# High-part products of a slab moved into the norm loop ahead of the last feed-forward

## The chip, the cores and the metric

The kernel runs on one core of a Trainium2 chip. The metric is device time in microseconds (us) of one execution, as the median of several; the profile is that of one execution, whose span runs from its first to its last instruction.

## The reference, cut to what matters

Two transformer blocks over 256 tokens of width 1024 run one after the other in float32. The place of the change is the end of the second, which has 16 more meta tokens in front:

```python
def _rmsnorm(x, g):
    y = x * lax.rsqrt(jnp.mean(x * x, axis=-1, keepdims=True) + EPS)
    return y * g
...
        mix = (gate_sb * (sb @ w_sb_out[l]) + gate_gla * (o @ w_gla_out[l])) @ w_o[l]
        h = h + _rmsnorm(mix, norm_mix_post[l])

        hn = _rmsnorm(h, norm_ffn_pre[l])
        up = hn @ w_ffn_up[l]                       # 1024 x 2816
        act = jax.nn.gelu(_causal_dwconv(up, conv_w[l], conv_b[l]), approximate=True)
        ffn = (act * (hn @ w_ffn_gate[l])) @ w_ffn_down[l]
        h = h + _rmsnorm(ffn, norm_ffn_post[l])
    return h[:, N_META:]
```

## The kernel before

**Layout.** Activations lie with the 1024 features in eight chunks `c` of 128 partitions and the tokens along the free dimension (columns LEAD = 14 to T2 = 272: 258 of them for the convolved half, 256 for the other). `h2` is the residual `h`, `xT` the projection `mix`, `sq` a ring of four buffers for squares.

**Products in high and low parts.** Each float32 operand is split in two: a high part in a rounded format (`w_h`, `xh`) and the rest (`w_l`, `xl`). A product is three: w_h x xh (line 620), w_h x xl (621) and w_l x xh (626). Weights come in slabs of 1024 x 256 (128 columns of `up` and 128 of `gate`) through two `raw` buffers: SyncE loads one when the low part of the slab two before is done (semaphore `w_lo`), ScalarE copies it to `w_h` when TensorE has done the slab two before (`w_hi`), VectorE subtracts to `w_l` (`w_lo`). Each slab is 48 products: two halves q (PSUM banks) x eight chunks k x three terms. The last feed-forward has 22 such slabs (m7 is its first one's number), and then the down projection.

**The norm ahead of it.** The factor of the norm isn't applied before the product: `xh` and `xl` hold h times the gain, and VectorE multiplies by `rstd` when it takes the result out of PSUM. So the products need only `h2`, while the sum of squares (TensorE with a matrix of ones, `sum_squares`, line 654, bank 7) runs beside.

**The loop over eight chunks** is written out on each engine; semaphores alone set the order. VectorE (`add_normed`, 2341) scales chunk c of the projection into `g_tmp` (2347); for odd c it adds it to `h2` (2351), for even c GpSimd does (`add_even`, 2581). GpSimd then makes the even high parts (`gains`, 2382), ScalarE the odd ones (1307) and all squares (1308, in `squares`). VectorE also makes the low part of chunk c - 2 inside the loop (`stream_low`, 1719), and afterwards the low part of the second slab (`low(M_GLO + 9)`) and the reciprocal of the root. TensorE does the sum of squares of chunk c and turns `h2` to token order by two transposes (`h_turn`, 996, banks 4, 5, 6 and 3); ScalarE copies the four turned pieces to `h_tok` (`take_h`, 1494). Then `ffn(2, ...)` begins: for each slab the high terms of half 0, its low terms, then half 1 (`up`); the second slab waits until all of `h_tok` is copied, as it uses banks 2 and 3.

**The feed-forward step** of slab f: VectorE takes the halves from PSUM (`f_a` 2016, `f_u` 2021), ScalarE makes c1 (1445), then the copy to `w_h` of slab f + 2 (1448), VectorE c2 (2024), c3 (2029) and the subtraction to `w_l` (2033), ScalarE the GELU (1452), GpSimd the product and the split of the hidden values (2460 to 2464).

Of the kernel before, what the change touches and what calls it, by code (L numbers as in the profile page):

```python
# [129 lines left out]
def build(nc, A, out):  # L130
    ctx = ExitStack()
    with ctx:
# [475 lines left out]
        def _(pe):  # L608
# [384 lines left out]
            def h_turn(c):  # L993

                for tb in range(2):
                    last = nc.tensor.transpose(bank[H_BANK[tb, c // 4]][:, 128 * (c % 4):128 * (c % 4) + 128],
                                               h2[:, c, META + 128 * tb:META + 128 * tb + 128], ident)
                    if c % 4 == 3:
                        last.then_inc(h_turned, 1)

            def ffn(l, norm, t0, t1, T=T1):
                m0, n0 = ffn_at[l][1], N_FFN[l]
                assert line["n"] == n0, (line["n"], n0)
# [19 lines left out]
                up(m0 % 2, m0, n0, 0, STREAMS[norm - 1])  # L1023
                if l == 2:
                    pe.wait_ge(h_tok_ready, 4)
                up((m0 + 1) % 2, m0 + 1, n0 + 2, 2)
# [219 lines left out]
            out_proj(M_GLO, (go_ready, 0), T2, None, source=(go_h, go_l), t0=LEAD)  # L1246
            out_proj(M_GLO + 4, (mix_ready, 0), T2, 6, t0=LEAD)
            keep_busy(4, 19)
            for c in range(8):
                sum_squares(7, T2, c, c + 1, LEAD)  # L1250
                if c == 4:
                    pe.wait_ge(proj_taken, N_FFN[2])
                h_turn(c)
            ffn(2, 8, LEAD, T2)


        @block.scalar
        def _(act):
# [178 lines left out]
            def ffn(l, T, func):  # L1437

                n0, m0 = ffn_at[l]

                def step(k, n, p, w0, b, slab, target, m, first):
# [4 lines left out]
                    act.wait_ge(raw_loaded[slab], target)  # L1446
                    act.wait_ge(proj_done, n + 2)
                    fn(w_h[:, m, :], raw[:, slab, :], ACT.Copy).then_inc(w_hi, 1)  # L1448
                    act.wait_ge(conv_ready, k + 1)
                    if not first:  # L1450
                        act.wait_ge(hid_full, k - 1)
                    fn(f_s[:, p, 0:T], f_c3[:, p, 0:T], func).then_inc(act_ready, 1)  # L1452

                def tap(name, f):
                    at = vcolc[name][0]
                    if isinstance(f, int):
                        return vecs[:, 1 + l, at + f:at + f + 1]
                    return vecs[:, 1 + l, bass.ds(f + at, 1)]

                for f in range(2):  # L1460
                    step(FC * l + f, N_FFN[l] + 2 * f, f, tap("w0", f), tap("b", f), (n0 + f) % 2, loaded[n0 + f + 2],
                         (m0 + f) % 2, l == 0)
# [223 lines left out]
        def _(dve):  # L1686
# [314 lines left out]
            def ffn(l, t0, t1, T=T1):  # L2001
# [7 lines left out]
                n0, m0 = ffn_at[l]  # L2009
                u0 = t1 - T  # L2010

                def step(k, n, b, p, f, slab, m, mb, first):
# [6 lines left out]
                    if not first:  # L2019
                        dve.wait_ge(hid_full, k - 1)  # L2020
                    V.tensor_tensor(f_u[:, p, 0:T], bank[b + 1][:, u0:t1], rstd[:, u0:t1], ALU.mult).then_inc(proj_taken, 1)  # L2021
                    dve.wait_ge(proj_taken, n + 2)
                    dve.wait_ge(c1_ready, k + 1)
                    V.scalar_tensor_tensor(out=f_c2[:, p, 0:T], in0=f_a[:, p, 1:1 + T], scalar=tap("w1", f),  # L2024
# [7 lines left out]
                    dve.wait_ge(w_hi, m + 1)  # L2032
                    V.tensor_tensor(w_l[:, mb, :], raw[:, slab, :], w_h[:, mb, :].bitcast(F32), ALU.subtract).then_inc(w_lo, 1)  # L2033

                for f in range(2):
                    step(FC * l + f, N_FFN[l] + 2 * f, 2 * f, f, f, (n0 + f) % 2, m0 + f + 2, (m0 + f) % 2, l == 0)
# [304 lines left out]
            def add_normed(i, t0, t1, norm=None):  # L2341
# [12 lines left out]
                if norm is not None:  # L2354
                    stream_low(norm, T2, h2, 6, LEAD)
                    stream_low(norm, T2, h2, 7, LEAD)
# [13 lines left out]
        def _(pool):  # L2370
# [203 lines left out]
            for o in range(8):  # L2574
                go_low(o)

            def add_even(i, c):

                pool.wait_ge(normed, c + 1)
                at = slice(LEAD, T2)  # L2580
                line.put(G.tensor_tensor(h2[:, c, at], h2[:, c, at], g_tmp[:, c % 4, at], ALU.add), h2_even)
                return h2_even, c // 2 + 1
# [48 lines left out]
```

## Time and profile before

| | us |
|---|---|
| median of three runs | 1154.58 |
| lowest, highest | 1153.19, 1154.68 |
| profiled execution, whole time | 1154.24 |
| its span | 1152.4 |
| busy of it: TensorE, VectorE, ScalarE, GpSimd | 1112.3, 724.7, 574.1, 453.1 |

Busy time overlaps between engines. The mean granted TensorE clock is 0.993 of full speed. In the profile, PE is TensorE, PEld its weight loads, DVE VectorE, ACT ScalarE, POOL GpSimd and SP SyncE; a name with q behind it is the engine's queue.

### The profile page before, as it was taken

The page shows a single profiled execution, that of the slowest core. Times are in us where ns is not written, and L with a number is a line of the kernel's source. Part 1 is how long each engine was busy: PE and PEld are TensorE (multiplying, and loading weights), DVE is VectorE, ACT ScalarE, POOL GpSimd, SP SyncE. Part 2 cuts the span into 40 slices and gives each one's busy share as a digit, 9 for nine tenths or more (in the row PEclk, how much of TensorE's full clock was granted, in tenths as well). Part 3 has the DMA queues.
Part 4 walks back from the last instruction along what each step waited for, and adds up shares of the span by engine and source line. Part 5 has one row for each costly group of instructions (what it writes and reads, how often), then busy time and mean ns, then how long its engine had stood idle before and what let it go on. Part 6 is the DMA issues. An engine that isn't in the chain of part 4 may idle for free.

```text
span 1152.4 us, 23523 instructions
## 1 busy us (share of the span) xinstructions
PE 1112.3 (97%) x9201; PEld 1064.2 (92%) x9201; DVE 724.7 (63%) x1015; ACT 574.1 (50%) x823; POOL 453.1 (39%) x436
## 2 busy tenths in 40 slices
PE   6999999999999999999999999998998989999998
PEld 6897699999999879999999989998998979999998
DVE  5776747777555847777736655366746667776543
ACT  4546745555444564555534447643446445444433
POOL 4464714666302651666612112203533023666400
PEclk9999999999999999999999999998999999999999
DMA  9730147666555325666655553333334445666552
GB/s 291 227 122 26 39 131 206 186 187 190 179 183 165 111 75 147 183 183 186 186 192 166 161 170 110 112 110 103 119 110 132 162 110 147 182 182 182 183 180 77
DMA packets 226407, 175.39 MB, mean 152 GB/s; under 512 B 8720, under 2 KB 207632, under 8 KB 226208
## 3 DMA queue, kind: packets, MB, share of 16 engines
q1 hardware_dynamic: 225056, 173.00, 50.4%
q10 hardware_dynamic: 1248, 1.35, 0.3%
q8 instruction: 52, 0.85, 0.3%
q14 instruction: 19, 0.16, 0.0%
q0 software_dynamic: 32, 0.03, 0.0%
HBM read 173.32 MB, written 1.05 MB: 151 GB/s over the span
## 4 chain that ended last, share of the span: by engine, by line
PE 80%; DVE 8%; ACT 6%; issue 3%; POOL 3%; DMA 0%; DVEq 0%; SPq 0%; ACTq 0%; POOLq 0%
PE psum L626 24%; PE psum L620 24%; PE psum L621 23%; DVE w_l L1701 2%; ACT work L1405 2%; ACT w_h L1269 2%; PE psum L1127 1%; PE psum L654 1%; POOL work L2564 1%; DVE work L1896 1%; PE psum L648 1%; POOL work L2566 1%; PE psum L744 1%; PE psum L1206 0%; PE psum L771 0%
## 5 line engine op out<-in xcount | busy, mean ns | idle before, releaser
L620 PE MATMUL psum<-xh,w_h 128*128 128x256 f32 (+2 forms) x1792 | 448.3, 287 | 10.3 <-ACT w_h L1326 7.7
L621 PE MATMUL psum<-xl,w_h 128*128 128x256 f32 (+2 forms) x1792 | 442.4, 284 | 0.0
L620 PEld LDWEIGHTS psum<-xh,w_h 128*128 128x128 f32 x1792 | 339.2, 189 | 14.3 <-ACT w_h L1326 7.7
L621 PEld LDWEIGHTS psum<-xl,w_h 128*128 128x128 f32 x1792 | 340.1, 190 | 0.6
L1701 DVE TENSOR_TENSOR w_l<-raw,w_h 128x2048 fp32r<-128x2048 f32 (+2 forms) x91 | 203.1, 2232 | 149.4 <-ACT w_h L1269 149.2
L1269 ACT ACTIVATE w_h<-raw 128x2048 fp32r<-128x2048 f32 x92 | 167.6, 1822 | 210.3 <-PE psum L626 198.6
L626 PE MATMUL psum<-xh,w_l 128*128 128x256 f32 (+2 forms) x1792 | 251.6, 283 | 1.3 <-DVE w_l L1701 1.3
L626 PEld LDWEIGHTS psum<-xh,w_l 128*128 128x128 f32 x1792 | 230.5, 189 | 1.9 <-DVE w_l L1701 1.7
L2460 POOL TENSOR_TENSOR work<-work 128x256 f32<-128x256 f32 x66 | 162.8, 2467 | 139.8 <-ACT work L1452 139.8
L2033 DVE TENSOR_TENSOR w_l<-raw,w_h 128x2048 fp32r<-128x2048 f32 x66 | 151.4, 2293 | 14.3 <-ACT w_h L1448 14.0
L620 PE MATMUL psum<-hid_h,w_h 128*128 128x256 f32 (+1 forms) x592 | 148.7, 282 | 1.1 <-DVE work L2324 0.8
L1448 ACT ACTIVATE w_h<-raw 128x2048 fp32r<-128x2048 f32 x66 | 126.6, 1918 | 17.1 <-PE psum L626 16.4
L621 PE MATMUL psum<-hid_l,w_h 128*128 128x256 f32 x528 | 131.7, 282 | 0.0
L1445 ACT ACTIVATE work<-work,vecs 128x256 f32<-128x256 f32 x66 | 39.7, 602 | 169.1 <-DVE work L2016 169.1
L620 PEld LDWEIGHTS psum<-hid_h,w_h 128*128 128x128 f32 x592 | 112.6, 190 | 1.6 <-issue 1.6
L621 PEld LDWEIGHTS psum<-hid_l,w_h 128*128 128x128 f32 x528 | 99.6, 189 | 0.1
L626 PE MATMUL psum<-hid_h,w_l 128*128 128x256 f32 (+1 forms) x592 | 95.0, 281 | 1.8 <-DVE w_l L1701 1.8
L626 PEld LDWEIGHTS psum<-hid_h,w_l 128*128 128x128 f32 x592 | 80.4, 189 | 2.4 <-DVE w_l L1701 2.4
L2021 DVE TENSOR_TENSOR work<-psum,rstd 128x256 f32<-128x256 f32 x66 | 28.0, 425 | 70.9 <-PE psum L626 70.7
L1729 DVE TENSOR_TENSOR big<-psum,rstd 128x258 f32<-128x258 f32 (+3 forms) x56 | 23.7, 427 | 61.8 <-PE psum L626 61.6
L2464 POOL TENSOR_TENSOR hid_l<-work,hid_h 128x256 f32 (+1 forms) x66 | 48.8, 740 | 10.7 <-POOL hid_h L2462 10.2
L2024 DVE SCALAR_TENSOR_TENSOR work<-work,vecs 128x256 f32<-128x256 f32 x66 | 32.3, 489 | 14.4 <-DVE work L2021 14.0
(311 smaller groups left out, 1411.3 us busy)
## 6 DMA issues: line engine op xcount, KB each, us to landing
raw<-in_ffn_w_gu SPq DMA_DIRECT2D x88, 512.0 KB, 4.7
raw<-in_w_in SPq DMA_DIRECT2D x26, 1024.0 KB, 5.2
raw<-in_ffn_w_down SPq DMA_DIRECT2D x40, 512.0 KB, 4.7
raw<-in_w_ffn_up SPq DMA_DIRECT2D x22, 512.0 KB, 4.0
raw<-in_w_ffn_gate SPq DMA_DIRECT2D x22, 512.0 KB, 5.2
raw<-in_w_ffn_down SPq DMA_DIRECT2D x20, 512.0 KB, 4.7
raw<-in_nsa_w_in SPq DMA_DIRECT2D x9, 1024.0 KB, 5.4
raw<-in_swa_w_qkv SPq DMA_DIRECT2D x5, 1024.0 KB, 5.6
```

The lines of the kernel that those rows point to most:

```text
L620: mm(dst, parts[0][:, k, cols], high, start=first, stop=False)
L621: mm(dst, parts[0][:, k, cols], low, start=False, stop=False)
L626: ins = mm(dst, parts[1][:, k, cols], high[:, kx, :], start=False, stop=last and (k, kx) == ks[-1])
L1269: fn(w_h[:, m % 2, 0:size], raw[:, n % 2, 0:size], ACT.Copy).then_inc(w_hi, 1)
L1445: fn(f_c1[:, p, 0:T], f_a[:, p, 0:T], ACT.Identity, scale=w0, bias=b).then_inc(c1_ready, 1)
L1448: fn(w_h[:, m, :], raw[:, slab, :], ACT.Copy).then_inc(w_hi, 1)
L1701: V.tensor_tensor(w_l[:, m % 2, 0:size], raw[:, n % 2, 0:size], w_h[:, m % 2, 0:size].bitcast(F32), ALU.subtract)\
L2021: V.tensor_tensor(f_u[:, p, 0:T], bank[b + 1][:, u0:t1], rstd[:, u0:t1], ALU.mult).then_inc(proj_taken, 1)
L2024: V.scalar_tensor_tensor(out=f_c2[:, p, 0:T], in0=f_a[:, p, 1:1 + T], scalar=tap("w1", f), in1=f_c1[:, p, 0:T], op0=ALU.mult, op1=ALU.add) ...
L2033: V.tensor_tensor(w_l[:, mb, :], raw[:, slab, :], w_h[:, mb, :].bitcast(F32), ALU.subtract).then_inc(w_lo, 1)
L2460: G.tensor_tensor(f_h[:, p, 0:T], f_s[:, p, 0:T], f_u[:, p, 0:T], ALU.mult).then_inc(hid_full, 1)
L2464: G.tensor_tensor(hl[:, at], f_h[:, p, 0:T], hh[:, at].bitcast(F32), ALU.subtract).then_inc(hidden_ready, 1)
```

## The change

- VectorE's `add_normed` does for every chunk a scaling and an addition; the additions of even chunks come to it from GpSimd. All eight low parts of the norm stand behind the loop.
- GpSimd keeps the scaling into the even high parts only.
- TensorE does, for each chunk of the loop, the four products of the chunk before with its high part: w_h and w_l of the first slab by `xh`, for both halves (`block_terms`). Behind the loop stand, in this order, the second slab's w_h x xh, half 0 and half 1 (half 1 after the first copy of `h_tok`, which frees bank 3), the first slab's w_h x xl, the second slab's w_h x xl, and its w_l x xh (`first_slabs`). The wait for the copies of the projection stands ahead of the loop.
- ScalarE's `take_h` waits for all turns and copies bank 3's piece first. In the first step of this feed-forward the copy to `w_h` comes ahead of c1, and VectorE's subtraction ahead of c2 (`ahead`).

```diff
+            def half_of(f, q):
+                a, b = SPANS[q]
+                return bank[2 * f + q][:, a:b], slice(128 * q, 128 * q + 128), slice(a, b)
+
+            def block_terms(k):
+                pe.wait_ge(xh_odd if k % 2 else xh_even, 4 * STREAMS[7] + k // 2 + 1)
+                if k == 0:
+                    pe.wait_ge(w_lo, m7 + 1)
+                for w in (w_h, w_l):
+                    for q in range(2):
+                        dst, cols, at = half_of(0, q)
+                        mm(dst, view(w, m7 % 2, KC, 256)[:, k, cols], xh[:, k, at], start=k == 0 and w is w_h, stop=False)
+
+            def first_slabs():
+                def terms(f, q, w, x, first=False, last=False):
+                    dst, cols, at = half_of(f, q)
+                    for k in range(KC):
+                        if x is xl and f == 0:
+                            pe.wait_ge(xl_ready, 8 * STREAMS[7] + k + 1)
...
+                pe.wait_ge(w_hi, m7 + 2)
+                terms(1, 0, w_h, xh, first=True)
+                pe.wait_ge(h_tok_ready, 1)
+                terms(1, 1, w_h, xh, first=True)
+                for q in range(2):
+                    terms(0, q, w_h, xl, last=True).then_inc(proj_done, 1)
+                for q in range(2):
+                    terms(1, q, w_h, xl)
+                pe.wait_ge(w_lo, m7 + 2)
+                for q in range(2):
+                    terms(1, q, w_l, xh, last=True).then_inc(proj_done, 1)
...
+            pe.wait_ge(proj_taken, N_FFN[2])
             for c in range(8):
                 sum_squares(7, T2, c, c + 1, LEAD)
-                if c == 4:
-                    pe.wait_ge(proj_taken, N_FFN[2])
                 h_turn(c)
+                if c:
+                    block_terms(c - 1)
+            block_terms(7)
+            first_slabs()
             ffn(2, 8, LEAD, T2)
...
-                for k, (tb, half) in enumerate(((0, 0), (1, 0), (0, 1), (1, 1))):
-                    act.wait_ge(h_turned, k + 1)
+                for tb, half in ((1, 1), (0, 0), (1, 0), (0, 1)):
+                    act.wait_ge(h_turned, 4)
...
                 for c in range(8):
-                    if c >= 4 and c % 2 == 0:
-                        dve.wait_ge(h2_even, c // 2 - 1)
                     line.put(V.scalar_tensor_tensor(out=g_tmp[:, c % 4, at], in0=xT[:, c, t0:t1], scalar=vec("g", 8 * i + c),
-                                                    in1=rstd[:, t0:t1], op0=ALU.mult, op1=ALU.mult), normed)
-                    if c % 2:
-                        line.settle()
-                        line.put(V.tensor_tensor(h2[:, c, at], h2[:, c, at], g_tmp[:, c % 4, at], ALU.add), h2_odd)
-                    if norm is not None and c >= 2:
-                        stream_low(norm, T2, h2, c - 2, LEAD)
+                                                    in1=rstd[:, t0:t1], op0=ALU.mult, op1=ALU.mult))
+                    line.settle()
+                    line.put(V.tensor_tensor(h2[:, c, at], h2[:, c, at], g_tmp[:, c % 4, at], ALU.add),
+                             h2_odd if c % 2 else h2_even)
...
-            add_normed(6, LEAD, T2, 7)
+            add_normed(6, LEAD, T2)
+            for c in range(8):
+                stream_low(7, T2, h2, c, LEAD)
             low(M_GLO + 9)
...
-            gains(7, T2, h2, lambda c: add_even(6, c), LEAD)
+            gains(7, T2, h2, lambda c: (h2_even, c // 2 + 1), LEAD)
```

## Rows read from the trace of the kernel before

**Rows 1.** The page's chain that ended last, by engine.
```profile
PE 80%; DVE 8%; ACT 6%; issue 3%; POOL 3%; DMA 0%; DVEq 0%; SPq 0%; ACTq 0%; POOLq 0%
```
**Rows 2.** Waits, 935 to 985 us: engine, line, releaser, total, times, longest.
```profile
PE psum L654 <- ACT sq L1308: 4.0, 7, 1.2
```
**Rows 3.** Windows: busy us and count of PE, PEld, DVE, ACT, POOL; clock, DMA.
```profile
780.00:785.00 5.00, 2.32 (x24) 2.12 (x24) 3.46 (x6) 4.80 (x5) 1.90 (x2) 1.00 0.44 131
785.00:790.00 5.00, 3.70 (x19) 3.59 (x20) 4.66 (x4) 1.11 (x1) 2.56 (x2) 0.51 0.24 83
...
942.00:947.00 5.00, 2.98 (x14) 2.14 (x15) 4.73 (x9) 2.36 (x6) 3.65 (x5) 1.00 0.00 0
```
**Rows 4.** Order of time, TensorE: start, duration, line, operation, count, idle before.
```profile
942.99 0.70 PE L654 MATMUL psum<-sq,ones 128*128 128x258 f32 x2 [1.23 <-ACT sq L1308]
...
951.95 0.70 PE L654 MATMUL psum<-sq,ones 128*128 128x258 f32 x2 [0.39 <-ACT sq L1308]
...
952.83 0.28 PE L621 MATMUL psum<-xl,w_h 128*128 128x258 f32 x1
...
964.09 0.28 PE L620 MATMUL psum<-xh,w_h 128*128 128x258 f32 x1
```
**Rows 5.** Order of time, VectorE, loop and first steps.
```profile
941.02 0.89 DVE L2347 SCALAR_TENSOR_TENSOR work<-xT,vecs,rstd 128x258 f32<-128x258 f32 x2
...
943.62 0.96 DVE L1719 SCALAR_TENSOR_TENSOR xl<-h,vecs,xh 128x258 fp32r<-128x258 f32 x1 [0.23 <-POOL xh L2382]
944.51 0.70 DVE L2347 SCALAR_TENSOR_TENSOR work<-xT,vecs,rstd 128x258 f32<-128x258 f32 x1
945.24 0.43 DVE L2351 TENSOR_TENSOR h<-h,work 128x258 f32<-128x258 f32 x1
945.59 0.48 DVE L1719 SCALAR_TENSOR_TENSOR xl<-h,vecs,xh 128x258 fp32r<-128x258 f32 x1
...
950.46 0.59 DVE L2351 TENSOR_TENSOR h<-h,work 128x258 f32<-128x258 f32 x1
950.97 1.27 DVE L1719 SCALAR_TENSOR_TENSOR xl<-h,vecs,xh 128x258 fp32r<-128x258 f32 x3
...
954.36 1.75 DVE L1693 RECIPROCAL rstd<-root 128x258 f32<-128x258 f32 x1
...
960.61 2.29 DVE L2033 TENSOR_TENSOR w_l<-raw,w_h 128x2048 fp32r<-128x2048 f32 x1 [0.55 <-ACT w_h L1448]
```
**Rows 6.** Order of time, GpSimd, in the loop: an addition and a scaling.
```profile
943.57 0.72 POOL L2581 TENSOR_TENSOR h<-h,work 128x258 f32<-128x258 f32 x1
944.39 1.00 POOL L2382 TENSOR_SCALAR xh<-h,vecs 128x258 fp32r<-128x258 f32 x1
```
**Rows 7.** Order of time, ScalarE, end of the loop and first step.
```profile
951.50 0.40 ACT L1308 ACTIVATE sq<-h 128x258 f32<-128x258 f32 x1
...
953.07 2.06 ACT L1494 ACTIVATE work<-psum 128x512 f32<-128x512 f32 x4
956.62 0.60 ACT L1445 ACTIVATE work<-work,vecs 128x256 f32<-128x256 f32 x1 [1.49 <-DVE work L2016]
958.66 1.92 ACT L1448 ACTIVATE w_h<-raw 128x2048 fp32r<-128x2048 f32 x1 [1.44 <-PE psum L626]
```
**Rows 8.** The chain in order of time: start, us, engine, tile, line.
```profile
930.36 0.43 PE psum L654 x2
...
952.65 0.22 PE psum L996 x2
```
**Rows 9.** Loads into raw, 925 to 1090 us, from issue to landing.
```profile
DMA to landing us min/median/max: 3.9/4.8/6.8
```
**Rows 10.** Order of time, ScalarE: a table load and the operation behind it.
```profile
683.13 1.28 ACT L1609 ACT_TABLE_LOAD   x1
685.57 0.56 ACT L1609 ACTIVATE work<-work 128x418 f32<-128x418 f32 x1 [1.15 <-DVE work L2176]
```
**Rows 11.** ScalarE's queue at line 1451 (ahead of GELU), 955 to 966 us.
```profile
L1451 ACTq EVENT_SEMAPHORE  x2: 17/17/17, 958.7 to 964.4; - x2
```

More of the change, by code:

```diff
@@ L999, in h_turn @@
                         last.then_inc(h_turned, 1)
+            m7 = ffn_at[2][1]
+            SPANS = [(LEAD, T2), (META, T2)]
+            def half_of(f, q):
[15 more added lines that the diff above has]
+                            pe.wait_ge(xl_ready, 8 * STREAMS[7] + k + 1)
+                        ins = mm(dst, view(w, (m7 + f) % 2, KC, 256)[:, k, cols], x[:, k, at], start=first and k == 0,
+                                 stop=last and k == KC - 1)
+                    return ins
+                pe.wait_ge(w_hi, m7 + 2)
[9 more added lines that the diff above has]
+                    terms(1, q, w_l, xh, last=True).then_inc(proj_done, 1)
             def ffn(l, norm, t0, t1, T=T1):
@@ L1021, in up @@
                                   xh[:, :, a:t1], True).then_inc(proj_done, 1)
-                up(m0 % 2, m0, n0, 0, STREAMS[norm - 1])
-                if l == 2:
+                if l < 2:
+                    up(m0 % 2, m0, n0, 0, STREAMS[norm - 1])
+                    up((m0 + 1) % 2, m0 + 1, n0 + 2, 2)
+                else:
                     pe.wait_ge(h_tok_ready, 4)
-                up((m0 + 1) % 2, m0 + 1, n0 + 2, 2)
                 with pe.Fori(0, (FC - 2) // 2) as i:
@@ L1439, in ffn, with step, slab_high @@
                 n0, m0 = ffn_at[l]
-                def step(k, n, p, w0, b, slab, target, m, first):
+                def step(k, n, p, w0, b, slab, target, m, first, ahead=False):
+                    def slab_high():
+                        act.wait_ge(raw_loaded[slab], target)
+                        act.wait_ge(proj_done, n + 2)
+                        fn(w_h[:, m, :], raw[:, slab, :], ACT.Copy).then_inc(w_hi, 1)
+                    if ahead:
+                        slab_high()
                     act.wait_ge(proj_taken, n + 1)
@@ L1445, in step @@
                     fn(f_c1[:, p, 0:T], f_a[:, p, 0:T], ACT.Identity, scale=w0, bias=b).then_inc(c1_ready, 1)
-                    act.wait_ge(raw_loaded[slab], target)
-                    act.wait_ge(proj_done, n + 2)
-                    fn(w_h[:, m, :], raw[:, slab, :], ACT.Copy).then_inc(w_hi, 1)
+                    if not ahead:
+                        slab_high()
                     act.wait_ge(conv_ready, k + 1)
@@ L1461, in ffn @@
                     step(FC * l + f, N_FFN[l] + 2 * f, f, tap("w0", f), tap("b", f), (n0 + f) % 2, loaded[n0 + f + 2],
-                         (m0 + f) % 2, l == 0)
+                         (m0 + f) % 2, l == 0, l == 2 and f == 0)
                 with act.Fori(0, (FC - 2) // 2) as i:
@@ L2010, in ffn, with step, slab_low @@
                 u0 = t1 - T
-                def step(k, n, b, p, f, slab, m, mb, first):
+                def step(k, n, b, p, f, slab, m, mb, first, ahead=False):
+                    def slab_low():
+                        dve.wait_ge(w_hi, m + 1)
+                        V.tensor_tensor(w_l[:, mb, :], raw[:, slab, :], w_h[:, mb, :].bitcast(F32), ALU.subtract).then_inc(w_lo, 1)
                     dve.wait_ge(proj_done, n + 1)
@@ L2021, in step @@
                     V.tensor_tensor(f_u[:, p, 0:T], bank[b + 1][:, u0:t1], rstd[:, u0:t1], ALU.mult).then_inc(proj_taken, 1)
+                    if ahead:
+                        slab_low()
                     dve.wait_ge(proj_taken, n + 2)
@@ L2030, in step @@
                                            in1=f_c2[:, p, 0:T], op0=ALU.mult, op1=ALU.add).then_inc(conv_ready, 1)
-                    dve.wait_ge(w_hi, m + 1)
-                    V.tensor_tensor(w_l[:, mb, :], raw[:, slab, :], w_h[:, mb, :].bitcast(F32), ALU.subtract).then_inc(w_lo, 1)
+                    if not ahead:
+                        slab_low()
                 for f in range(2):
-                    step(FC * l + f, N_FFN[l] + 2 * f, 2 * f, f, f, (n0 + f) % 2, m0 + f + 2, (m0 + f) % 2, l == 0)
+                    step(FC * l + f, N_FFN[l] + 2 * f, 2 * f, f, f, (n0 + f) % 2, m0 + f + 2, (m0 + f) % 2, l == 0,
+                         l == 2 and f == 0)
                 with dve.Fori(0, (FC - 2) // 2) as i:
@@ L2339, in copy_chunk, with add_normed @@
                 line.put(V.tensor_copy(xT[:, c, t0:t1], bank[bank_of(n)][:, t0:t1]), proj_taken)
-            def add_normed(i, t0, t1, norm=None):
+            def add_normed(i, t0, t1):
                 factor(i, t1, t0)
@@ L2344, in add_normed @@
                 for c in range(8):
-                    if c >= 4 and c % 2 == 0:
-                        dve.wait_ge(h2_even, c // 2 - 1)
                     line.put(V.scalar_tensor_tensor(out=g_tmp[:, c % 4, at], in0=xT[:, c, t0:t1], scalar=vec("g", 8 * i + c),
-                                                    in1=rstd[:, t0:t1], op0=ALU.mult, op1=ALU.mult), normed)
-                    if c % 2:
-                        line.settle()
-                        line.put(V.tensor_tensor(h2[:, c, at], h2[:, c, at], g_tmp[:, c % 4, at], ALU.add), h2_odd)
-                    if norm is not None and c >= 2:
-                        stream_low(norm, T2, h2, c - 2, LEAD)
-                if norm is not None:
-                    stream_low(norm, T2, h2, 6, LEAD)
-                    stream_low(norm, T2, h2, 7, LEAD)
+                                                    in1=rstd[:, t0:t1], op0=ALU.mult, op1=ALU.mult))
+                    line.settle()
+                    line.put(V.tensor_tensor(h2[:, c, at], h2[:, c, at], g_tmp[:, c % 4, at], ALU.add),
+                             h2_odd if c % 2 else h2_even)
             for c in range(8):
@@ L2575, in _ @@
                 go_low(o)
[L2577 to L2582, printed above, removed]
-            gains(7, T2, h2, lambda c: add_even(6, c), LEAD)
+            gains(7, T2, h2, lambda c: (h2_even, c // 2 + 1), LEAD)
             ffn(2, T1)
```

## The prediction, made before the changed kernel ran

> **What bounds the kernel now.** I read the page's chain of what ended last first: TensorE holds 80% of it, VectorE and ScalarE 14% together [rows 1]. So an edit pays only where TensorE stands still, or where it takes TensorE work away. This change takes none away: every matrix product stays. I therefore looked for idle time of TensorE around the last norm. The waits between 935 and 985 us show seven halts, 4.0 us together, at line 654 (the sums of squares) for ScalarE's squares [rows 2]. The windows show the same: from 942 to 947 us TensorE has work in 2.98 us of 5 [rows 3]. These halts lie inside one loop over eight chunks. In it, VectorE makes a scaled chunk, every other addition, and also the low part of an earlier chunk, while GpSimd makes the other additions and the even high parts. TensorE has only a sum and two turns for each chunk.
>
> In TensorE's order of time the loop's first sum starts at 942.99 and its last at 951.95. The second product of the first slab starts at 952.83, which by the spacing of 0.12 us puts the slab's start at 952.71. The third slab starts at 964.09. So 96 products take 11.38 us, 0.1185 us each [rows 4]. From there TensorE runs slab on slab. The question is therefore when the third slab can start; all that lies behind it moves with it, as long as high and low parts of the weights keep ahead.
>
> **VectorE's loop, shortened.** In the loop of after VectorE has, for each chunk, one scaling (line 2347) and one addition (2351), and the eight low parts (1719) come behind. Undisturbed, a scaling takes 0.48 us and an addition 0.43, the gap between them is 0.03, and the next scaling starts 0.35 after the addition's start (945.24 to 945.59) [rows 5]: 0.86 us a chunk. GpSimd keeps only its scaling into the high part, 1.00 us for every even chunk. Under one of these, VectorE's scaling at 944.51 took 0.70 and its addition at 950.46 took 0.59 [rows 5, 6]. So a pair of chunks costs 1.72 plus 0.22 to 0.38 us; I take 2.0. The loop starts at 941.02 as before. Chunk 1 is added at 943.1, chunk 7 at 941.02 + 4 x 2.0 + 0.08 = 949.1; before, the last addition ended at 951.05. From an addition's end to its square's end on ScalarE (high part, then square) are 0.85 us (951.05 to 951.90) [rows 7]. So TensorE can start sum 1 at 944.0 and sum 7 at 950.0.
>
> **TensorE's loop, filled.** Each turn of the loop gets four products of the slab before (w_h and w_l, two halves), 4 x 0.1185 = 0.47 us. A sum and its turns cost between 0.65 us (0.43 for a sum in a packed stretch and 0.22 for two transposes in the chain) [rows 8] and 0.76 us (951.95 to 952.71, after a halt) [rows 4]. I take 0.71, the middle, as the products between them let weights load ahead, but the next wait cuts in. One turn is then 1.18 us, more than VectorE's 1.0: TensorE itself becomes the pace. From sum 1 at 944.0, seven turns and the last block of four end at 944.0 + 8.29 + 0.47 = 952.8. By VectorE alone it would be 950.0 + 0.71 + 0.95 = 951.7, so VectorE has 1.1 us in hand and its contention costs nothing unless it passes that. The even high parts of GpSimd are ready 1.0 us behind their addition, chunk 6 by 949.1, and are needed after 951: covered. The wait for all eight copies of the projection, now ahead of the loop, costs nothing: the root of the norm before, with which the loop opens, is itself made from those copies.
>
> **Behind the loop.** Of the 96 products of two slabs 32 are done, 64 are left: 7.58 us. The third slab starts at 952.8 + 7.6 = 960.4 where it was 964.09: **3.7 us gained**. In short, the loop with a third of two slabs' products inside takes as long as the loop without. With 0.65 and 0.76 for sum and turns the gain is 4.2 and 3.4.
>
> Does each operand come in time?
> - Bank 3 is wanted at 952.8 + 0.95 = 953.8. ScalarE's four copies take 2.06 us (0.51 each) [rows 7]; the last turn ends about 951.9, so the reordered first copy is out at 952.8. Slack 1.0. That all four copies wait for the last turn costs nothing, since before too they ran behind the root.
> - The low parts of the norm: VectorE's subtraction of slab two ended as the reciprocal started, at 954.36, and so began about 952.1 [rows 5]. Now eight low parts at 0.40 us (three of them fill 1.27, overlapping) [rows 5] start at 949.1 and end at 952.3. They are wanted at 954.7. The subtraction and reciprocal then stand where they stood, 952.3 to 954.4 to 956.1, and so does the load of the fourth slab, which the subtraction releases at 954.4.
> - The third slab's high part: both halves of the first slab done at 952.8 + 4 x 0.95 = 956.6, seen by ScalarE 0.25 us later (the first slab's end, 952.71 + 5.69 = 958.40, to 958.66 before) [rows 4, 7]; 1.92 us of copy ends at 958.8, wanted at 960.4. This copy is put ahead of the first convolution step, which it delays; the f_u of the first step waits for the same signal anyway. Its low part on VectorE: 958.9 to 961.1 (2.29 us), wanted at 960.4 + 1.9 = 962.3. Slack 1.6 and 1.2.
> - The fourth slab's: the convolution's c2 and c3 now stand behind that subtraction; they are of the scaling's kind, 0.48 us each with gaps, done 962.1 [rows 5]; f_a of the second step at 962.4, c1 (0.60) to 963.1 [rows 7], copy to 965.0, subtraction to 967.2. Wanted at 966.1 and 968.0. Slack 1.1 and 0.8, the smallest. Its load, released at 954.4, lands in 3.9 to 6.8 us, 961.4 at worst [rows 9]: covered. After this one, a step's cycle of f_a, c1, copy and subtraction is about 5.2 us against the slab's 5.69, so a lag is made up.
> - That slack hangs on ScalarE's table load (1.28 us) ahead of the first GELU. If it starts only once c3 is done, the copy ends at 966.2 and the subtraction at 968.5: 0.1 to 0.5 us of halt, gain 3.2. In the one place where the wait shows, the load ran from 683.13 while its data came only at 685.57 [rows 10], and the queue's wait ahead of the GELU is passed at 958.7, before c3 [rows 11]. So I take it as hidden, under idle time of ScalarE from 959.4 to 960.7.
>
> The profiled execution took 1154.24 us with a span of 1152.4; with 3.7 off it is 1150.5. The median of the three runs, 1154.58, lies 0.34 above. I forecast 1150.8.
>
> **Rivals.** (a) GpSimd and VectorE exclude one another. Then each GpSimd scaling puts its whole 1.0 us into VectorE's pair: 1.72 + 1.0 = 2.7, chunk 7 is added at 951.9, sum 7 starts at 952.8, the 64 start at 954.5, the third slab at 962.0: gain 2.0, 1152.5. Against it: the scaling at 944.51 ran inside GpSimd's of 944.39 and the addition at 945.24 took 0.43 while that one went on [rows 5, 6]. For it: GpSimd's additions did stretch a VectorE operation to 0.96, but this change takes them away [rows 5, 6]. Chance 0.12.
> The Trainium skill, "SBUF — State Buffer", section "SBUF: two separate sides", says that a VectorE instruction with two SBUF inputs and a GpSimd one that reads SBUF hold a shared port exclusively, "the other fully blocks". By that rule this rival is the forecast; the trace agrees with it for GpSimd's additions and not for its scaling (0.70 where 0.48 plus 0.88 of waiting would stand).
> (b) The weights' chain is later than TensorE: the GELU's table load waits, or the first step's reordering costs more than its 0.8 to 1.6 us of slack. Every tenth beyond the slack is lost once. With the late table load 1151.3; chance 0.12. To undo the gain wholly it needs 3.7 + 0.8 = 4.5 us more than worked out.
> (c) Slower: TensorE's clock falls to 1.2 GHz behind the sparse start of the loop. It does so elsewhere: at 785 to 790 us the granted clock is 0.51, after five microseconds with TensorE busy for 2.32 [rows 3]. Ten microseconds at that level where TensorE has work queued lose 5 us and give 1150.8 + 5 = 1155.8. The point is 7.4 us at the lower level, which eat 3.7. Against it: 942 to 947 with 2.98 of 5 kept 1.00 [rows 3], and the loop gets fuller. Chance 0.05.
>
> **How the numbers follow.** Forecast 0.71 (gain 3.4 to 4.2, 1150.3 to 1151.2), (a) 0.12, (b) 0.12, (c) 0.05. What can be told from no change is about 0.2%, 2.3 us: faster means under 1152.3. The forecast and nearly all of (b) are faster, (a) is mostly within, (c) divides between within and slower; with some room for the spread of the runs (1153.19 to 1154.68) that makes 0.80, 0.15, 0.05. The range goes to 1149.8 below, for a fast set of runs, and 1152.6 above, to take in (a).
>
> **What would show it.** In the loop of after: TensorE without halts from about 944, sums 1.2 us apart; VectorE's last addition at 949; the third slab's first product at about 960.4; its ScalarE copy starting at 956.9; the table load before c3's end; no halt of TensorE at lines 620 or 626 behind. Sums spaced as the squares come (1.3 us or more) would show (a), a halt at 966 to 968 (b), a granted clock under 1 between 942 and 965 (c). The prediction is wrong if the third slab starts after 962 or TensorE halts again in the slabs behind it.

## The result, and the profile after

| | before | after |
|---|---|---|
| median, us | 1154.1 (7 runs, 1152.4 to 1154.68) | 1149.79 (7 runs, 1148.43 to 1150.62) |
| profiled execution, us | 1154.24 | 1149.11 |
| its span, us | 1152.4 | 1146.9 |

The ratio is 0.9961, 95% interval 0.9951 to 0.9971: faster by 4.5 us, with an interval of 3.3 to 5.7. The gain forecast was 3.7 us, and the measured median lies just under the lower end of the range, 1149.8.

The order of time of TensorE in the kernel after (start, duration, line, operation, count, idle before) answers to [rows 4]. Line 1017 is `block_terms`, 1026 `first_slabs`.

```profile
941.15 0.67 PE L654 MATMUL psum<-sq,ones 128*128 128x258 f32 x2 [0.80 <-ACT sq L1353]
...
942.48 0.70 PE L654 MATMUL psum<-sq,ones 128*128 128x258 f32 x2 [0.43 <-ACT sq L1353]
943.02 0.38 PE L996 MATMUL psum<-early,h 128*128 128x128 f32 x2
943.16 0.48 PE L1017 MATMUL psum<-xh,w_h 128*128 128x258 f32 x2
943.48 0.40 PE L1017 MATMUL psum<-xh,w_l 128*128 128x258 f32 x2
943.71 0.60 PE L654 MATMUL psum<-sq,ones 128*128 128x258 f32 x2
...
949.37 0.60 PE L654 MATMUL psum<-sq,ones 128*128 128x258 f32 x2
...
950.98 2.06 PE L1026 MATMUL psum<-xh,w_h 128*128 128x258 f32 x16
952.88 3.96 PE L1026 MATMUL psum<-xl,w_h 128*128 128x258 f32 x32
956.68 2.06 PE L1026 MATMUL psum<-xh,w_l 128*128 128x258 f32 x16
958.58 0.28 PE L620 MATMUL psum<-xh,w_h 128*128 128x258 f32 x1
...
960.50 1.12 PE L626 MATMUL psum<-xh,w_l 128*128 128x258 f32 x8
```

After the second sum no halt is left in the loop or in the first four slabs. The chain of what ended last runs, in the kernel after, through TensorE alone from there into the third slab:

```profile
946.14 0.43 PE psum L654 x2
946.58 0.22 PE psum L996 x2
946.80 0.48 PE psum L1017 x4
947.28 0.43 PE psum L654 x2
...
951.14 7.60 PE psum L1026 x64
```

One turn of the loop is 0.43 + 0.22 + 0.48 = 1.13 us; only the first turn behind the halt took 1.23 (942.48 to 943.71). VectorE's loop in the order of time, which answers to [rows 5], keeps ahead of that:

```profile
939.61 0.49 DVE L2406 SCALAR_TENSOR_TENSOR work<-xT,vecs,rstd 128x258 f32<-128x258 f32 x1
940.13 0.43 DVE L2409 TENSOR_TENSOR h<-h,work 128x258 f32<-128x258 f32 x1
...
940.99 0.59 DVE L2409 TENSOR_TENSOR h<-h,work 128x258 f32<-128x258 f32 x1
941.50 0.48 DVE L2406 SCALAR_TENSOR_TENSOR work<-xT,vecs,rstd 128x258 f32<-128x258 f32 x1
942.01 0.43 DVE L2409 TENSOR_TENSOR h<-h,work 128x258 f32<-128x258 f32 x1
...
946.62 0.59 DVE L2409 TENSOR_TENSOR h<-h,work 128x258 f32<-128x258 f32 x1
947.13 3.26 DVE L1771 SCALAR_TENSOR_TENSOR xl<-h,vecs,xh 128x258 fp32r<-128x258 f32 x8
...
952.52 1.75 DVE L1745 RECIPROCAL rstd<-root 128x258 f32<-128x258 f32 x1
```

A pair takes 1.88 us (940.13 to 942.01), 0.94 a chunk.

**Where the time went.** A profiled span falls into three: the start of the loop (VectorE's first scaling), M from there to the third slab's first low products (line 626), and the rest. Before: 941.02 + 24.99 + 186.39 = 1152.4. (24.99: the products of line 626 at 966.01.) After: 939.61 + 20.89 + 186.40 = 1146.9. So M gives 4.10 us, the rest nothing. The other 1.41 us of the spans' 5.5 lie ahead of the loop, in code that is the same in both.

The whole time is the span and something outside it, and that isn't the same in both. It was 1.84 us in the profiled execution before and 2.21 after; in the 72 executions of the kernel before that ran beside the experiments it was 1.75 to 1.87 (1.80 on the average), in the 21 of the changed kernel 2.13 to 2.23 (2.18). So about 0.38 of the 4.10 us don't reach the whole time. The first two experiments show with which part of the change they go.

### The profile page after: what moved, and what is told of

Same layout as the page of the kernel before. It is cut to its first block, busy times and chain, and to the rows that moved or that the text cites. A ratio compares the mean times of both kernels' runs of the same rounds, so it can differ in the third digit from the quotient of the medians.

```text
span 1146.9 us, 23523 instructions
## 1 busy us (share of the span) xinstructions
PE 1109.6 (97%) x9201; PEld 1062.5 (93%) x9201; DVE 726.7 (63%) x1019; ACT 573.9 (50%) x823; POOL 450.2 (39%) x432
## 4 chain that ended last, share of the span: by engine, by line
PE 78%; DVE 7%; ACT 6%; issue 3%; POOL 2%; DMA 2%; SPq 0%; DVEq 0%; ACTq 0%; POOLq 0%
PE psum L626 23%; PE psum L620 23%; PE psum L621 23%; DVE w_l L1753 2%; ACT w_h L1314 2%; DMA raw<-in_nsa_w_in 2%; ACT work L1450 2%; PE psum L1169 1%; PE psum L654 1%; POOL work L2620 1%; DVE work L1948 1%; PE psum L648 1%; PE psum L1026 1%; POOL work L2622 1%; PE psum L744 1%
## 5 line engine op out<-in xcount | busy, mean ns | idle before, releaser
L620 PE MATMUL psum<-xh,w_h 128*128 128x256 f32 (+3 forms) x1760 | 440.3, 287 | 10.2 <-ACT w_h L1371 7.5
L621 PE MATMUL psum<-xl,w_h 128*128 128x256 f32 (+3 forms) x1760 | 434.3, 284 | 0.0
L620 PEld LDWEIGHTS psum<-xh,w_h 128*128 128x128 f32 (+1 forms) x1760 | 333.0, 189 | 14.1 <-ACT w_h L1371 7.5
L621 PEld LDWEIGHTS psum<-xl,w_h 128*128 128x128 f32 (+1 forms) x1760 | 333.9, 190 | 0.6
L626 PE MATMUL psum<-xh,w_l 128*128 128x256 f32 (+3 forms) x1760 | 246.8, 283 | 1.4 <-DVE w_l L1753 1.4
L626 PEld LDWEIGHTS psum<-xh,w_l 128*128 128x128 f32 (+1 forms) x1760 | 226.2, 189 | 2.3 <-DVE w_l L1753 2.0
L1781 DVE TENSOR_TENSOR big<-psum,rstd 128x258 f32<-128x258 f32 (+3 forms) x56 | 23.7, 427 | 62.9 <-PE psum L626 62.8
L2083 DVE SCALAR_TENSOR_TENSOR work<-work,vecs 128x256 f32<-128x256 f32 x66 | 35.4, 537 | 16.8 <-DVE work L2078 12.6
```

The lines of the kernel that those rows point to most:

```text
L620: mm(dst, parts[0][:, k, cols], high, start=first, stop=False)
L621: mm(dst, parts[0][:, k, cols], low, start=False, stop=False)
L626: ins = mm(dst, parts[1][:, k, cols], high[:, kx, :], start=False, stop=last and (k, kx) == ks[-1])
```

## The experiments

Each kernel is read by its M, which is the same to 0.02 us wherever one kernel was profiled twice or more, and by its whole time, which scatters by some microseconds. The rest behind M was 186.38 to 186.47 us in all profiles. The expectations of the first four count D instead, which ends at the third slab's first product; M ends 1.92 us later, before and after. Four kernels (one product more, two products instead of four, low parts back, GpSimd out) ran once each, for the profile: of them only M is read; their whole times were 1148.62, 1150.30, 1150.88 and 1151.11.

**The two loops alone.** From the kernel before, VectorE's and GpSimd's part of the change (the first call makes eight scalings and additions):

```diff
-            add_normed(6, LEAD, T2, 7)
+            add_normed(6, LEAD, T2)
+            for c in range(8):
+                stream_low(7, T2, h2, c, LEAD)
...
-            gains(7, T2, h2, lambda c: add_even(6, c), LEAD)
+            gains(7, T2, h2, lambda c: (h2_even, c // 2 + 1), LEAD)
```

> The kernel before with VectorE's and GpSimd's loop of after alone (scaling and addition for every chunk on VectorE, low parts behind, GpSimd only scaling); TensorE and ScalarE stay as before. D is the stretch from the loop's first scaling to the third slab's first product: 23.07 us before (941.02 to 964.09), 18.97 after (939.61 to 958.58). Theory: VectorE paces this loop; its last square ends 8.45 us after the loop's start as in the trace of after, the first slab starts 0.80 later, 96 products take 11.38: D = 20.6, 2.4 us under before, about 1151.7 us. Rival (the shortened loop is worth little, the moved products are all): D near 23, 1154.

M was 22.61: 2.38 us gained, where 2.4 was expected. The whole time was 1152.16 us (11 runs) against 1153.13, ratio 0.9991 (0.9982 to 1.0000), a gain of 0 to 2.1 us. All eleven have the 2.13 to 2.23 us outside the span that the changed kernel has, so of the 2.38 us 2.0 are left, inside that interval. TensorE's order of time in this run has a halt for every odd chunk, 1.88 us apart, so VectorE and ScalarE pace it:

```profile
943.56 0.70 PE L654 MATMUL psum<-sq,ones 128*128 128x258 f32 x2 [0.30 <-ACT sq L1308]
...
945.44 0.70 PE L654 MATMUL psum<-sq,ones 128*128 128x258 f32 x2 [0.30 <-ACT sq L1308]
```

**The products alone.** The changed kernel with the loops of before:

```diff
+                    if c >= 4 and c % 2 == 0:
+                        dve.wait_ge(h2_even, c // 2 - 1)
...
+                    if norm is not None and c >= 2:
+                        stream_low(norm, T2, h2, c - 2, LEAD)
...
+            gains(7, T2, h2, lambda c: add_even(6, c), LEAD)
```

> The changed kernel with VectorE's and GpSimd's loop of before: TensorE's moved products, ScalarE's order of copies and the first step's order stay. Theory: the last sum starts as before, 10.93 us into the loop; 0.65 for it and its turns, 0.95 for two blocks of four, 64 products 7.58: D = 20.1, 2.9 us under before, about 1151.2 us. The two parts alone then give 2.4 + 2.9 = 5.3 us where together they give 4.1, because together TensorE and no longer VectorE paces the loop. Rival (products alone make the gain): D near 19, 1149.8. Rival (parts add up): this one 4.1 - 2.4 = 1.7 us under before, D = 21.4.

M was 22.18: 2.81 us gained (2.9 expected). Whole time 1150.98 us (12 runs), ratio 0.9977 (0.9966 to 0.9988); outside the span lie 1.75 to 1.84 us, as in the kernel before. So the extra 0.38 us come with VectorE's and GpSimd's part of the change, not with TensorE's. Why is open: the profile shows nothing outside the span. The two parts alone give 2.38 + 2.81 = 5.19 us, together 4.10. So neither the theory that the products alone do it nor that the parts add up holds: once both are in, the loop's pace goes from VectorE to TensorE, and 1.1 us of the sum can't be had.

**The order of the four copies undone.**

```diff
-                pe.wait_ge(h_tok_ready, 1)
+                pe.wait_ge(h_tok_ready, 4)
...
-                for tb, half in ((1, 1), (0, 0), (1, 0), (0, 1)):
-                    act.wait_ge(h_turned, 4)
+                for k, (tb, half) in enumerate(((0, 0), (1, 0), (0, 1), (1, 1))):
+                    act.wait_ge(h_turned, k + 1)
```

> The changed kernel with ScalarE's old order of the four copies (bank 3 last), so that TensorE waits for all four before it uses bank 3. Theory: the copies end at 952.43 in the trace of after where TensorE wants bank 3 at 951.93, so it halts for 0.55 us: D = 19.5, about 1150.3 us. Rival (the order is covered): D = 19.0.

M was 21.52, 0.63 us more, and TensorE's order of time shows the halt between the halves of the second slab (starts of 952.15 and 953.65, where 0.95 is the work):

```profile
952.15 1.12 PE L1026 MATMUL psum<-xh,w_h 128*128 128x258 f32 x8
953.65 0.61 PE L1026 MATMUL psum<-xh,w_h 128*128 128x256 f32 x3 [0.38 <-ACT work L1546]
```

This small edit carries 0.6 of the 4.1 us. (Whole time 1150.91, ratio 0.9976, 0.9965 to 0.9987.)

**The first step's order undone.**

```diff
-                         (m0 + f) % 2, l == 0, l == 2 and f == 0)
+                         (m0 + f) % 2, l == 0)
...
-                         l == 2 and f == 0)
```

> The changed kernel with the first feed-forward step in the old order (c1, copy, GELU; c2, c3, subtraction). Theory: VectorE idles 1.86 us before the subtraction in the trace of after, so c2 and c3 fit there, the copy comes 0.1 us later at most, and D stays 18.97; the GELU of the first step comes some 3 us earlier and the fourth slab's subtraction earlier too. About 1149.8 us. Rival (the new order is what lets the third slab come in time): a halt of TensorE at 958 to 960, D 19.3 or more.

M was 20.87, the same; whole time 1148.58 (5 runs), ratio 0.9960 (0.9945 to 0.9975). (The first hunk is ScalarE's, the second VectorE's.) The GELU of the first step came at 957.43 with the loop's start at 938.54, 18.9 us in, against 20.9 (960.51 from 939.61) in the kernel after, and the fourth slab's subtraction 22.7 us in instead of 23.7. So this part of the change buys nothing here; it takes 1 us from the slack of the fourth slab.

**One product more for each chunk.**

```diff
+                dst, cols, at = half_of(1, 0)
+                mm(dst, view(w_h, (m7 + 1) % 2, KC, 256)[:, k, cols], xh[:, k, at], start=k == 0, stop=False)
...
-                terms(1, 0, w_h, xh, first=True)
```

> The changed kernel with one product more for each chunk in the loop (second slab, half 0, w_h x xh) and those eight taken out behind it. M is the start of the third slab's first low products after the loop's first scaling: 24.99 us before, 20.89 after. Theory (TensorE paces the filled loop, so moving more into it moves nothing): sums 1.25 us apart instead of 1.13, M = 20.9. Rival (VectorE paces, gaps are left): M = 20.9 - 0.95 = 19.9.

M was 20.88. The sums came 1.25 us apart on the average (947.09 to 948.33 below), and what left the part behind came back in the loop:

```profile
947.09 0.60 PE L654 MATMUL psum<-sq,ones 128*128 128x258 f32 x2
...
948.22 0.28 PE L1021 MATMUL psum<-xh,w_h 128*128 128x258 f32 x1
948.33 0.60 PE L654 MATMUL psum<-sq,ones 128*128 128x258 f32 x2
```

**Two products a chunk instead of four.**

```diff
-                for w in (w_h, w_l):
+                for w in (w_h,):
...
+                for q in range(2):
+                    terms(0, q, w_l, xh)
                 pe.wait_ge(w_hi, m7 + 2)
```

> The changed kernel with the w_l products of the first slab behind the loop: two products a chunk inside instead of four. Theory: TensorE then needs 0.65 + 0.24 = 0.9 us a chunk, VectorE's 0.94 paces; the last sum starts 8.5 us into the loop as in the run with the loops alone, then 0.65 + 0.47 and 80 products (9.5): third slab 19.15, M = 21.1, 0.2 us later than with four. So half of the products brings nearly the whole gain. Rival (every product moved in is gained): 16 x 0.1185 = 1.9 us lost, M = 22.8.

M was 21.14, 0.25 us more. Half of the moved products brings all but this of the gain: with two in the loop TensorE's sums come at VectorE's pace, two of them in 1.9 us; with four they come at TensorE's own:

```profile
945.28 0.69 PE L654 MATMUL psum<-sq,ones 128*128 128x258 f32 x2
...
947.16 0.70 PE L654 MATMUL psum<-sq,ones 128*128 128x258 f32 x2
...
949.05 0.69 PE L654 MATMUL psum<-sq,ones 128*128 128x258 f32 x2
```

**The low parts back in VectorE's loop.**

```diff
+                    if c >= 2:
+                        stream_low(7, T2, h2, c - 2, LEAD)
...
-            for c in range(8):
+            for c in (6, 7):
                 stream_low(7, T2, h2, c, LEAD)
```

> The changed kernel with the low parts of chunk c - 2 back in VectorE's loop (0.40 us each), all additions still on VectorE. Theory: VectorE's 1.34 us a chunk passes TensorE's 1.13; five low parts stand ahead of the last addition: 7.6 + 2.0 = 9.6, last square 10.45, 0.65 + 0.95 and 64 products: M = 21.7, 0.8 us lost. Rival (low parts are hidden beside TensorE): M = 20.9.

M was 21.78, 0.89 us more. VectorE had 0.19 us a chunk in hand; 0.40 more pass it, and TensorE halts for a square again:

```profile
948.44 0.70 PE L654 MATMUL psum<-sq,ones 128*128 128x258 f32 x2 [0.19 <-ACT sq L1353]
```

**The squares first, the blocks one chunk earlier.**

```diff
-                if c:
-                    block_terms(c - 1)
-            block_terms(7)
+                block_terms(c)
...
+                    if i == 7:
+                        line.put(fn(sq[:, c % 4, t0:T], src[:, c, t0:T], ACT.Square), sq_ready)
                     if c % 2 and i in STREAMS and i > 0:
                         line.put(fn(xh[:, c, t0:T], src[:, c, t0:T], ACT.Copy, scale=vec("g", 8 * i + c)), xh_odd)
```

> The changed kernel with ScalarE's square ahead of its high part in this norm and each block of four products directly behind its own chunk's turns, not one chunk later. Theory: TensorE paces the loop, and what is left idle in it are 0.43 us ahead of the second sum; block 0 fills it (its high part is ready 2.16 us into the loop) and the second square comes 0.42 earlier. The first slab's blocks then end at 2.28 + 0.47 + 7 x 1.13 = 10.65 instead of 11.37: M = 20.2, 0.7 us under the changed kernel, about 1149 us. Rival (the slack of the weights' chain is used up): a halt of TensorE at the third or fourth slab, M 20.2 but the end no earlier.

M was 20.22, 0.67 us less than the changed kernel's. The edit has two parts, the order on ScalarE and the place of the blocks; they weren't tried apart. The halt ahead of the second sum is filled by block 0 in TensorE's order of time:

```profile
941.11 0.67 PE L654 MATMUL psum<-sq,ones 128*128 128x258 f32 x2 [0.80 <-ACT sq L1350]
941.62 0.38 PE L996 MATMUL psum<-early,h 128*128 128x128 f32 x2
941.79 0.50 PE L1017 MATMUL psum<-xh,w_h 128*128 128x258 f32 x2
942.13 0.40 PE L1017 MATMUL psum<-xh,w_l 128*128 128x258 f32 x2
942.37 0.60 PE L654 MATMUL psum<-sq,ones 128*128 128x258 f32 x2
```

The rest behind M was 186.41, so nothing took it back. The whole time was 1150.17 (10 runs), ratio 0.9969 (0.9958 to 0.9980): it doesn't show the 0.7 us.

**The changed kernel again.**

> The changed kernel once more, beside the others of this round. Theory: an execution is the loop's start + M + 186.4 us; M is 20.9 each time, and the start scatters between 938.5 and 941.0 with the clock that TensorE is granted from 70 to 80 us (0.83 or 1.00), in code that the change doesn't touch. So M = 20.9 whatever the whole time is, and the start lies near 939.1 or 940.6. Rival (the change moves the start): the start always near 939.5, the kernel before always at 941.

M was 20.89, the start 940.58, with a mean granted clock of 0.83 from 70 to 80 us; whole time 1150.75 (7 runs), ratio 0.9973 (0.9962 to 0.9985). So the early start of the first profile, 939.61, doesn't belong to the change.

**Without the filler products.**

```diff
-            keep_busy(4, 19)
```

> The changed kernel without the 19 filler products that TensorE does while the root, the reciprocal and the first scaling run (keep_busy); they compute nothing that is used. TensorE then stands still from 937.1 to 941.2, four microseconds, and half idle to 942.5. Theory of the clock rival: the granted clock falls to 0.5 somewhere in the loop, sums come over 1.5 us apart there and M grows by 2 us or more. Rival (the moved products keep the clock up by themselves): M = 20.9, granted clock 1.00.

M was 22.91 in the profiled execution, 2.0 us more, and the windows (busy and count of PE, PEld, DVE, ACT, POOL, then clock and DMA) show the clock fall to its lower level of 1.2 GHz behind 3.9 us of standstill. The first sum behind it already took 1.20 us instead of 0.67:

```profile
941.97 1.20 PE L654 MATMUL psum<-sq,ones 128*128 128x258 f32 x2 [3.89 <-ACT sq L1352]
```

```profile
937.00:942.00 5.00, 1.01 (x5) 0.36 (x3) 3.27 (x5) 3.11 (x5) 0.52 (x1) 0.88 0.68 181
942.00:947.00 5.00, 5.00 (x17) 4.01 (x18) 4.83 (x12) 3.29 (x8) 2.81 (x3) 0.50 0.00 0
947.00:952.00 5.00, 5.00 (x36) 4.58 (x36) 4.97 (x12) 1.24 (x4) 1.11 (x1) 0.94 0.00 0
```

The same windows in the kernel after, with the filler:

```profile
937.00:942.00 5.00, 4.20 (x25) 2.34 (x22) 4.06 (x6) 3.18 (x5) 1.11 (x1) 1.00 0.49 125
942.00:947.00 5.00, 4.57 (x33) 4.10 (x33) 4.82 (x11) 3.32 (x9) 2.94 (x3) 1.00 0.00 0
```

In all fifteen profiles with the filler, the kernel before's among them, the clock was 1.00 from 942 to 967 us. So in the execution without it the moved products didn't hold the clock by themselves: they come behind the first sum, when it has already fallen. The seven whole times (median 1150.53) aren't longer than the changed kernel's 1150.75 beside them, though the profiled execution took 1152.0, so how often the clock falls without the filler isn't settled.

**GpSimd out of the loop** (the even high parts on ScalarE).

```diff
-                    if c % 2 and i in STREAMS and i > 0:
+                    if (c % 2 or i == 7) and i in STREAMS and i > 0:
...
-            gains(7, T2, h2, lambda c: (h2_even, c // 2 + 1), LEAD)
```

> The changed kernel with the even high parts of this norm on ScalarE too, so that GpSimd does nothing in the loop. It measures what GpSimd's scaling costs VectorE: theory: the odd additions take 0.43 us instead of 0.59 and VectorE needs 0.87 us a chunk instead of 0.94; a whole exclusion would have shown 1 us a pair. ScalarE needs 0.84 a chunk. TensorE paces the loop, so M stays 20.9.

The odd additions took 0.43 us and a pair 1.72 (VectorE's order of time), so GpSimd's scaling had cost 0.16 a pair. M was 20.74, not the 20.9 expected. The second sum, for which TensorE waits, came 2.72 us into the loop (944.47 with the start at 941.75) instead of 2.87: the stretch of the first odd addition lies ahead of it and is paid, that of the later ones isn't.

```profile
943.13 0.43 DVE L2409 TENSOR_TENSOR h<-h,work 128x258 f32<-128x258 f32 x1
...
944.85 0.43 DVE L2409 TENSOR_TENSOR h<-h,work 128x258 f32<-128x258 f32 x1
```

```profile
944.47 0.70 PE L654 MATMUL psum<-sq,ones 128*128 128x258 f32 x2
```

**The squares first again, with the new and with the old step order, beside the changed kernel.** (An earlier repeat, which also had twelve filler products and a power in place of root and reciprocal, gave no result.)

> The kernel with the squares first and each block directly behind its chunk's turns once more, on the same chip as the changed kernel. Theory: M = 20.2 against 20.9, rest 186.4, whole time 0.7 us lower on the average, which the scatter of the loop's start (938.5 to 941.8 so far) may hide in medians. Rival (something behind M takes it back): rest over 186.4.

> The same with the first step's old order (c1 before the copy, c2 and c3 before the subtraction). Theory: f_a stands at 14.7 us by VectorE's reciprocal, c1 to 15.75, copy to 17.6, wanted at 18.3; subtraction to 19.85, wanted at 20.2: still covered, M = 20.2. Rival (with less time the new order is needed): the copy or the subtraction comes late, M = 20.4 or more.

> The changed kernel a third time beside the two. M = 20.9, rest 186.4; the start tells whether the whole time lies below or above 1149.8: with TensorE's clock 1.00 from 70 to 80 us it starts near 939.5 and lies under, with 0.83 near 940.7 and lies over.

| | start | M | rest | whole, us (runs) | ratio to before |
|---|---|---|---|---|---|
| squares first | 941.66 | 20.22 | 186.42 | 1149.15 (6) | 0.9956 (0.9944 to 0.9968) |
| the same, old step order | 940.50 | 20.23 | 186.47 | 1150.29 (5) | 0.9964 (0.9952 to 0.9977) |
| changed | 939.06 | 20.89 | 186.45 | 1150.53 (7) | 0.9969 (0.9958 to 0.9981) |

M fits all three. The step order is still of no use. The squares-first kernel's M is 0.67 us less than the changed kernel's; in whole times its 16 runs average 1149.6 and the changed kernel's 21 average 1150.1, which points the same way and settles nothing. The expectation on the start failed: the squares-first kernel started at 941.66 with the clock at 1.00 from 70 to 80 us. That window alone doesn't set the start, but the clock ahead of the loop as a whole goes with it. If the span up to 940 us is cut into stretches of 10 us and what their mean clock lacks to 1.00 is added up, times 10 us, the sum is 5.1 to 5.2 us in seven of the sixteen profiles, which started at 938.54 to 940.43; 6.8 in seven, which started at 940.27 to 941.02; and 8.5 in two, at 941.66 and 941.75. The profile of the kernel before has 6.8, the first of the changed kernel 5.1, and its second, again with 6.8, started at 940.58. So most of the 1.41 us ahead of the loop goes with the clock of that one execution.

## Why the prediction was right or wrong, point by point

**What failed is the step from the rows to the whole time, "How the numbers follow".** Three of its terms were off, and its range was too narrow below.

- *TensorE's turn* was mis-sized. I took 0.71 us for a sum and its turns, the middle of 0.65 and 0.76; it measured 0.65, and the turn 1.13 us instead of 1.18. Only the first turn took 1.23. From the second sum to the end of the last block 8.50 us passed where 8.76 stood, and the second sum came 2.87 us into the loop, not 2.98. Together 0.37: the gain in M is 4.10 us where 3.7 stood, inside the 3.4 to 4.2 worked out from the rows, at its better end.
- *What lies outside the span* was carried over unchanged, without a reason ("with 3.7 off it is 1150.5"). It grew by 0.38 us.
- *The anchor* was the three runs' median, 1154.58. The same kernel then had 1154.1 over seven runs and, in later rounds, 1153.13 to 1154.18.

With the measured terms the sum is 1154.1 - 4.10 + 0.38 = 1150.4; the first median of the changed kernel was 1149.79, the later ones 1150.75 and 1150.53. The range ended at 1149.8, 0.5 us below the best sum of the rows, and the anchor's error alone takes that up. A range of that kind has to be as wide as the medians' own scatter, here half a microsecond to one on either side, on top of the bounds of the cost. By rounds, the three of the changed kernel average 1150.13 us over 21 runs and the kernel before beside them 1153.86 over 35: 3.7 us. That this is the gain forecast is luck: M gave 0.37 more than worked out, and the part outside the span took 0.38 back.

The mechanism, that TensorE would pace the filled loop, held: one product more a chunk left M where it was, two fewer cost 0.25 us, though the work of the two, 8 chunks by 0.24 us (half of the 0.48 for four), is 1.9.

**VectorE's loop.** A pair was put at 2.0 us and took 1.88; the last addition ended 7.6 us into the loop, forecast 8.1. Under GpSimd's scaling only the addition grew, 0.43 to 0.59; the scaling kept its 0.48. The 2.0 us stood between 0.22 for a scaling that grows and 0.38 for both. That VectorE's contention costs nothing while it has 1.1 us in hand holds from the second pair on; the first pair's 0.15 us is paid, as the run without GpSimd shows.

**Behind the loop**, forecast against measured in the kernel after (ScalarE's order of time):

```profile
950.38 2.05 ACT L1546 ACTIVATE work<-psum 128x512 f32<-128x512 f32 x4
955.32 1.92 ACT L1491 ACTIVATE w_h<-raw 128x2048 fp32r<-128x2048 f32 x1 [2.88 <-PE psum L1026]
...
957.74 1.28 ACT L1504 ACT_TABLE_LOAD   x1
960.51 0.42 ACT L1504 ACTIVATE work<-work 128x256 f32<-128x256 f32 x1 [1.48 <-DVE work L2088]
...
961.35 1.90 ACT L1491 ACTIVATE w_h<-raw 128x2048 fp32r<-128x2048 f32 x1
```

Bank 3's copy was out at 950.9 and wanted at 951.9: slack 1.0 as forecast, and the run with the old order lost 0.6. The third slab's copy ended at 957.2, wanted at 958.6: slack 1.3, forecast 1.6; its start came 0.54 us after the first slab's last product, not 0.25. The fourth slab's copy ended at 963.3, wanted at 964.3. Its low part had the smallest slack, as forecast: VectorE's subtraction below ended at 965.6, wanted at 966.2, slack 0.6 where 0.8 stood. The table load ended at 959.02, 1.5 us ahead of the end of c3, as taken from [rows 10, 11].

```profile
963.28 2.29 DVE L2068 TENSOR_TENSOR w_l<-raw,w_h 128x2048 fp32r<-128x2048 f32 x1 [0.65 <-ACT w_h L1491]
```

**The rivals.** (a) Exclusion of GpSimd and VectorE: it fell for this pair. It asks for 2.7 us a pair; 1.88 was measured, and 1.72 with GpSimd idle. The Trainium skill, "SBUF — State Buffer", section "SBUF: two separate sides", has the second of the two block until the first is done; here an addition that starts 0.33 us into GpSimd's 1.11 us grows by 0.16, so for this pair of operations the measurement decides against it. For GpSimd's additions I had read [rows 5, 6] as agreement. They stretch VectorE more, but there too the operation at 943.62 ended 0.29 us after the addition beside it, less than the 0.48 it takes alone; so, as far as GpSimd's rough spans show it, the two overlapped in part.

(b) The weights' chain: no halt at lines 620 or 626 at the third or fourth slab, in any run; with the old step order the slack is larger. I had not weighed that the reordering might be useless.

(c) The clock: 1.00 through the whole stretch in the kernel after, with the filler in; in the one profile without it, it fell. The rival had the right place and a cover that I had not named, the filler.

## What to carry to other kernels

When an engine waits for another in a loop, later work of its own can be put into its waits for nothing, but only until its turn is as long as the other's. Work out both turns (here 0.94 and 1.13 us), and expect two edits that fill the same waits to give less together (4.1) than apart (5.2). Look for the wait that is still left ahead of the filled loop: with the squares first and each block behind its own chunk, block 0 filled it, worth 0.7 us of this stretch. Where the gain is of the size of the runs' scatter, read it as a stretch between two events of the trace, check what lies outside the span as well (0.4 us here), and set the range of the whole time by the scatter of medians.

## What the runs showed of the hardware that I had not expected

- Behind a standstill of 3.9 us of TensorE its clock was 0.50 in one profiled execution, and M was 2.0 us longer; with 19 filler products of 3.25 us in the standstill it was 1.00 in fifteen profiles.
- GpSimd's one-input scaling (1.11 us) stretches a two-input addition on VectorE from 0.43 to 0.59 us and leaves the scaling before it at 0.48. GpSimd's two-input addition (0.72 to 0.91 us in the kernel before) goes with VectorE operations of 0.83 to 0.96 us that take 0.43 to 0.48 alone.
- From 70 to 80 us, long before the change, the mean granted clock was 0.83 in seven of the sixteen profiles and 1.00 in nine, in one and the same kernel too (1.00 and 0.83 in the changed kernel's first two). The 0.83 is a mean of the two levels: within it the clock falls to 0.50, with TensorE at work without a break before and after. The windows of the kernel after, of the same kernel profiled again, and of one microsecond in the kernel before:

```profile
70.00:80.00 10.00, 10.00 (x89) 10.00 (x88) 9.17 (x16) 4.72 (x7) 9.16 (x10) 1.00 0.32 106
```

```profile
70.00:80.00 10.00, 10.00 (x75) 10.00 (x75) 8.01 (x14) 3.16 (x6) 9.19 (x10) 0.83 0.32 106
```

```profile
76.00:77.00 1.00, 1.00 (x6) 1.00 (x6) 0.93 (x3) 0.00 (x0) 0.92 (x2) 0.50 0.87 299
```

- 0.38 us of the whole time lie outside the profiled span in every kernel with the new loops on VectorE and GpSimd (2.13 to 2.25 us against 1.75 to 1.87), and in none with the old ones.
